# A decoder step's first modulation group in four pairs of output columns, interleaved with the first four projection units

**Profiler page.** The page is one execution under the profiler, slowest core; times in us unless marked ns, Lnnn a source line. Parts: engine busy times, 40 slices in busy tenths (PEclk is TensorE's granted clock), DMA queues, the critical chain, the costliest instruction groups (busy, mean ns, idle before and its releaser), DMA issues.

```text
span 1875.2 us, 25089 instructions
## 1 busy us (share of the span) xinstructions
PE 1792.2 (96%) x10228; PEld 1493.0 (80%) x10228; DVE 1423.5 (76%) x1695; ACT 1091.5 (58%) x1089; POOL 78.8 (4%) x70
## 2 busy tenths in 40 slices
PE   5998999999999998998999999999999999999997
PEld 2996676999998976767888888888888888888875
DVE  3866858555448758688888888888888888888986
ACT  3855333333327744427677677676767767767753
POOL 0100000000000000002000000000000000000440
PEclk7999999999999999998999999999999999999999
DMA  9746446543366453157999999999999999999981
GB/s 376 267 142 215 147 164 225 225 158 114 129 213 262 147 204 123 63 180 322 392 368 375 370 367 377 369 378 361 372 380 370 371 368 373 375 359 368 408 314 47
DMA packets 97368, 522.10 MB, mean 278 GB/s; under 512 B 8704, under 2 KB 9120, under 8 KB 45920
## 3 DMA queue, kind: packets, MB, share of 16 engines
q1 hardware_dynamic: 90336, 489.62, 69.1%
q0 software_dynamic: 6912, 30.81, 4.3%
HBM read 501.19 MB, written 19.21 MB: 278 GB/s over the span
## 4 chain that ended last, share of the span: by engine, by line
PE 76%; DVE 14%; ACT 4%; DMA 3%; issue 1%; POOL 1%; SPq 1%; DVEq 0%; ACTq 0%; POOLq 0%
PE bank L740 73%; DVE wlo L490 3%; DVE work L1935 1%; PE bank L1272 1%; DMA work<-y_rows,taken_at 1%; ACT L1419 1%; ACT whi L484 1%; ACT work L1419 1%; DMA raw<-in_ada 1%; DMA raw<-in_w_in 1%; SPq L613 1%; DVE hT L1839 1%; PE bank L995 1%; DVE work L1936 1%; DVE work L2272 0%
## 5 line engine op out<-in xcount | busy, mean ns | idle before, releaser
L490 DVE TENSOR_TENSOR wlo<-raw,whi 128x2048 fp32r<-128x2048 f32 (+1 forms) x412 | 920.4, 2275 | 185.7 <-ACT whi L484 184.3
L484 ACT ACTIVATE whi<-raw 128x2048 fp32r<-128x2048 f32 (+1 forms) x412 | 759.4, 1889 | 82.4 <-PE bank L740 71.4
L740 PE MATMUL bank<-whi,hg_high 128*128 128x512 f32 x896 | 362.7, 405 | 0.9 <-DVE wlo L490 0.9
L740 PE MATMUL bank<-whi,hg_low 128*128 128x512 f32 x896 | 356.2, 398 | 0.0
L740 PE MATMUL bank<-wlo,hg_high 128*128 128x512 f32 x896 | 355.8, 397 | 0.0
L740 PE MATMUL bank<-hh,whi 128*128 128x320 f32 x944 | 297.9, 316 | 15.6 <-DVE hl L1865 5.0
L740 PE MATMUL bank<-hh,wlo 128*128 128x320 f32 x944 | 292.7, 310 | 0.0
L740 PE MATMUL bank<-hl,whi 128*128 128x320 f32 x944 | 292.5, 310 | 0.0
L1419 ACT ACTIVATE work<-bank 128x512 f32<-128x512 f32 (+5 forms) x199 | 90.7, 481 | 200.7 <-PE bank L740 179.7
L740 PEld LDWEIGHTS bank<-hh,whi 128*128 128x128 f32 x944 | 178.9, 189 | 35.3 <-issue 24.0
L740 PEld LDWEIGHTS bank<-whi,hg_low 128*128 128x128 f32 x896 | 169.8, 190 | 41.3
(11 more groups left out here) (293 smaller groups left out, 1757.1 us busy)
## 6 DMA issues: line engine op xcount, KB each, us to landing
raw<-in_moe SPq DMA_DIRECT2D x336, 1024.0 KB, 5.2
raw<-in_ada SPq DMA_DIRECT2D x56, 1024.0 KB, 5.3
raw<-in_w_in SPq DMA_DIRECT2D x30, 1024.0 KB, 8.6
raw<-in_gu SPq DMA_DIRECT2D x22, 1024.0 KB, 4.9
raw<-in_down SPq DMA_DIRECT2D x16, 704.0 KB, 4.1
raw<-in_w_out SPq DMA_DIRECT2D x8, 1024.0 KB, 4.9
x_rows<-work POOLq DMA_DIRECT2D x8, 512.0 KB, 9.3
work<-in_s_gdn POOLq DMA_DIRECT2D x2, 2048.0 KB, 12.7
```

Source lines behind the costliest of these rows:

```text
L484: ac.activation(whi[:, part(n), 0:width(n)], raw[:, slot, 0:width(n)], ACT.Copy).then_inc(S("w_high"), 1)
L490: ve.tensor_tensor(wlo[:, slot, 0:width(n)], raw[:, slot, 0:width(n)], whi[:, part(n), 0:width(n)], ALU.subtract).then_inc(S("w_low"), 1)
L740: return pe.matmul(out, lhsT, rhs, start=start, stop=stop, **k)
```

**Starting point.**

| | before |
|---|---|
| time, median of 3 (us) | 1878.77 (1876.19 to 1879.17) |
| profiled execution: time / span (us) | 1877.02 / 1875.2 |
| mean granted TensorE clock | 0.981 |
| TensorE busy | 1792.2 us, 96% |
| VectorE busy | 1423.5 us, 76% |
| ScalarE busy | 1091.5 us, 58% |
| bytes moved | 522.10 MB, mean 278 GB/s |

**Reference program.**

```python
def trunk(x, c, s_gla, s_gdn, s_conv):
    cs = jax.nn.silu(c)
    for l in range(DEPTH):                                   # DEPTH = 2, D_MODEL = 1024
        mod = (cs @ w_ada[l] + b_ada[l])[:, None, :]         # 1024 x 6144
        sh1, sc1, gt1, sh2, sc2, gt2 = jnp.split(mod, 6, axis=-1)
        h = rmsnorm(x, norm_mix[l]) * (1 + sc1) + sh1
        mix, sa, sb, sc_ = mixer(h, ...)                     # begins with proj = h @ w_in
        x = x + gt1 * mix
        h = rmsnorm(x, norm_ffn[l]) * (1 + sc2) + sh2
        x = x + gt2 * (swiglu(h, ...) if l % 2 == 0 else moe(h, ...))
```

**Patch.** Group 0 is cut by output columns and not by input rows alone: pair j is fetched as two 1 MB chunks (`half`), each holding four of the eight row tiles for the 256 shift columns and the 256 scale columns that tiles 2j and 2j+1 of the norm need. The four row tiles of a chunk go to the four 32-row strips of one bank, so each pair's bank holds four partial sums per column; a matmul with a constant 0/1 matrix (`fold`) turns them and adds them up. With pair j its two tiles of the norm, their parts, and the corresponding two of eight accumulation steps of projection units 0 to 3 can run. The ring takes chunks 0 to 3, two weight slots, chunks 4 to 7. The input x is fetched ahead of the ring. ScalarE makes its parts of weight slot 0 behind pair 0's eviction and of slot 1 behind pair 0's tiles, VectorE in like manner.

```diff
--- before.py
+++ after.py
...
 
-    yield from ada(0, *range(KD - 1))
-    yield from weights(AT_IN[0], 1)
-    yield from ada(0, KD - 1)
-    yield from weights(AT_IN[0] + 1, H_IN - 1)
+    yield from ada(0, 0, 1, 2, 3)
+    yield from weights(AT_IN[0], 2)
+    yield from ada(0, 4, 5, 6, 7)
+    yield from weights(AT_IN[0] + 2, H_IN - 2)
     yield from ada(1, *range(KD))
     yield from ada(2, *range(KD))
...
+    put(f, CF, "fold", (i % 32 == j)[:, 0:NC_])
...
             sp.dma_start(cf[:, :], A["cf"]).then_inc(S("const_in"), 16)
+            sp.dma_start(xT[:], A["xT"]).then_inc(S("x_in"), 16)
...
+                elif what[1] == 0:
+                    pair, half = what[2] // 2, what[2] % 2
+                    first = 2 * (pair // 2) + half
+                    columns = A["ada"][first:first + 5:4, :, :].rearrange("s p (r c) -> p r s c", r=4)
+                    columns = columns[:, :, :, (pair % 2) * 2 * P:(pair % 2 + 1) * 2 * P]
+                    sp.dma_start(raw[:, at % SLOTS, :].rearrange("p (r s c) -> p r s c", r=4, s=2), columns)\
+                      .then_inc(landed[at % SLOTS], 16)
                 else:
                     _, x, k = what
                     chunks = A["ada"][8 * x + k // 4:8 * x + 8:2, :, (k % 4) * CH:(k % 4 + 1) * CH]
                     sp.dma_start(v3(raw[:, at % SLOTS, :], 4), chunks.rearrange("g p c -> p g c")).then_inc(landed[at % SLOTS], 16)
-                if what == ("ada", 0, 3):
-                    sp.dma_start(xT[:], A["xT"]).then_inc(S("x_in"), 16)
                 if what == ("w", 2):
                     sp.dma_start(CBF, A["cb"]).then_inc(S("late_in"), 16)
                     sp.dma_start(wrt[:, :, :], A["wrt"]).then_inc(S("late_in"), 16)
...
+            def ada_pair(j):
+
+                for half in range(2):
+                    slot, value = place("ada", 0, 2 * j + half)
+                    pe.wait_ge(landed[slot], value)
+                    if j and half == 0:
+                        pe.wait_ge(S("ada_rows"), j)
+                    for q in range(4):
+                        k = 4 * half + q
+                        ins = mm(B[4][32 * q:32 * q + 32, :], small[:, k * NC_:k * NC_ + 32],
+                                 raw[:, slot, q * CH:(q + 1) * CH], half == 0, half == 1)
+                    ins.then_inc(S("ada_mm"), 1)
+
+            def fold_pair(j):
+
+                pe.wait_ge(S("ada_rows"), j + 1)
+                if j:
+                    pe.wait_ge(S("ada_done"), j)
+                for b in range(4):
+                    ins = mm(B[5][:, b * NC_:(b + 1) * NC_], AROW[0][:, b * P:(b + 1) * P], cst("fold"), True, True)
+                ins.then_inc(S("ada_turned"), 1)
+
+            def project_pair(j):
+
+                for u in range(4):
+                    n = AT_IN[0] + u // 2
+                    split_in(pe, n)
+                    wh, wl = (v3(x, KD) for x in parts(n))
+                    c = slice((u % 2) * P, (u % 2 + 1) * P)
+                    for k in (2 * j, 2 * j + 1):
+                        if u == 0:
+                            after(pe, "hl_in", 0, k + 1)
+                        mm3(PBANK[u][:, 0:T], wh[:, k, c], wl[:, k, c], hh[:, k, :], hl[:, k, :], k == 0, False)
+
+            for j in range(KD):
+                sum_squares(1, hT, j)
+            for j in (0, 1):
+                ada_pair(j)
+                fold_pair(j)
+            for j in (2, 3):
+                project_pair(j - 2)
+                ada_pair(j)
+                fold_pair(j)
+            project_pair(2)
             for l in range(DEPTH):
-                if l == 0:
-                    for j in range(KD):
-                        sum_squares(1, hT, j)
-                    ada(0, 4, 5, 6, 7)
-                    ada_turn(0)
...
-                    for k in range(KD):
+                    for k in range(KD) if l or u > 3 else (6, 7):
...
+            def ada_pair_rows(j):
+
+                ac.wait_ge(S("ada_mm"), 2 * j + 2)
+                if j:
+                    ac.wait_ge(S("ada_turned"), j)
+                act(AROW[0], B[4][:, :], ACT.Copy).then_inc(S("ada_rows"), 1)
+
+            def first_norm():
+
+                for j in range(4):
+                    ada_pair_rows(j)
+                    if j == 0:
+                        high.to(AT_IN[0])
+                    for k in (2 * j, 2 * j + 1):
+                        ac.wait_ge(S("hx_norm"), k + 1)
+                        act(hh[:, k, 0:TP], hT[:, k, 0:TP], ACT.Identity, bias=md(0)[:, k, 0:1]).then_inc(S("hh"), 1)
+                    pair = slice(2 * j, 2 * j + 2)
+                    ac.wait_ge(S("hs_norm"), j + 1)
+                    act(hh[:, pair, TP:], hT[:, pair, TP:], ACT.Copy).then_inc(S("hh_sample"), 1)
+                    if j == 0:
+                        high.to(AT_IN[0] + 1)
...
+            def ada_pair_add(j):
+
+                ve.wait_ge(S("ada_turned"), j + 1)
+                pair = slice(2 * j, 2 * j + 2)
+                sums = mod[:, 0:16, :].rearrange("p (s j) n -> p s j n", s=2)[:, :, pair, :]
+                folded = B[5][:, 0:4 * NC_].rearrange("p (s j n) -> p s j n", s=2, j=2)
+                do(tt(sums, folded, last(v3(bada[:, 0:16], 2)[:, :, pair], NC_), ALU.add), "ada_done")
+                do(stt(md(8)[:, pair, :], md(8)[:, pair, :], 1.0, last(col("nm0")[:, pair], NC_), ALU.add, ALU.mult))
+
+            def first_norm():
+
+                A_, B_ = md(8), md(0)
+                hs = hT[:, :, TP:].rearrange("p k (s u) -> p k s u", s=NSEQ)
+                ve.wait_ge(S("ss_norm"), 1)
+                do(ts(rv[:, :], B[0][:, 0:T], 1.0 / D, EPS, ALU.mult, ALU.add), "var_norm")
+                refine(("norm", 1), rs[:, :], rv[:, :], rt[:, :])
+                do(tt(hT[:, :, TP:], xT[:, :, TP:], mid(rs[:, TP:], KD), ALU.mult))
+                for j in range(4):
+                    pair = slice(2 * j, 2 * j + 2)
+                    ada_pair_add(j)
+                    for k in (2 * j, 2 * j + 1):
+                        go(stt(hT[:, k, 0:TP], xT[:, k, 0:TP], A_[:, k, 0:1], rs[:, 0:TP], ALU.mult, ALU.mult), "hx_norm")
+                    do(tt(hs[:, pair], hs[:, pair], last(A_[:, pair, 1:], LSEQ), ALU.mult))
+                    go(tt(hs[:, pair], hs[:, pair], last(B_[:, pair, 1:], LSEQ), ALU.add), "hs_norm")
+                    if j == 0:
+                        low.to(AT_IN[0])
+                    ve.wait_ge(S("hh_sample"), j + 1)
+                    go(tt(hl[:, pair, TP:], hT[:, pair, TP:], hh[:, pair, TP:], ALU.subtract))
+                    for k in (2 * j, 2 * j + 1):
+                        ve.wait_ge(S("hh"), k + 1)
+                        go(stt(hl[:, k, 0:TP], hT[:, k, 0:TP], B_[:, k, 0:1], hh[:, k, 0:TP], ALU.add, ALU.subtract), "hl_in")
+                    if j == 0:
+                        low.to(AT_IN[0] + 1)
+                low.to(AT_IN[0] + 2)
```

More of the change, by code:

```diff
@@ L167 @@
 N_CF = _pack(CF, [("ident", P), ("ones", P), ("tri", P), ("tri_s", TS), ("strict", P), ("seq", NSEQ), ("block", TS), ("seq4", NSEQ // 2), ("eps", 1),
-                  ("first_row", NE), ("limit", NE), ("first_taken", NE), ("first_more", NE)])
+                  ("first_row", NE), ("limit", NE), ("first_taken", NE), ("first_more", NE), ("fold", NC_)])
 CB = {}
@@ L636, in _ @@
                         sp.dma_start(expert_rows(YMORE, e * (MAXPASS - 1) + (r - 1)), YE).then_inc(S("e_out_again"), 16)
-            sp.wait_ge(S("hs_norm"), 10)
+            sp.wait_ge(S("hs_norm"), 12)
             for first, n in ((0, 2), (2, 2), (4, 2), (6, 1), (7, 1)):
@@ L791, in ada @@
                     slot, value = place("ada", x, k)
-                    if k == 0 and x:
-                        pe.wait_ge(S("ada_done"), x)
+                    if k == 0:
+                        pe.wait_ge(S("ada_done"), x + 3)
                     pe.wait_ge(landed[slot], value)
@@ L800, in ada_turn @@
             def ada_turn(x):
-                pe.wait_ge(S("ada_rows"), x + 1)
+                pe.wait_ge(S("ada_rows"), x + 4)
                 for j in range(4):
@@ L805, in ada_turn @@
                 ins.then_inc(S("ada_turned"), 1)
-            ada(0, 0, 1, 2, 3)
-            for l in range(DEPTH):
-                if l == 0:
-                    for j in range(KD):
-                        sum_squares(1, hT, j)
-                    ada(0, 4, 5, 6, 7)
-                    ada_turn(0)
+            def ada_pair(j):
[36 more added lines that the diff above has]
+            project_pair(2)
+            for l in range(DEPTH):
                 for u in range(UNITS):
@@ L1215, in _ @@
                 if k in (0, 2):
-                    pe.wait_ge(S("hs_norm"), 4 * DEPTH - 1 + k // 2)
+                    pe.wait_ge(S("hs_norm"), 4 * DEPTH + 1 + k // 2)
                 ins = mm(B[0][0:NE, 0:T], wrt[:, k, :], hT[:, k, :], k == 0, k == KD - 1)
@@ L1451, in norm @@
             def norm(t, shift, parts, seeded=False):
-                if t == 1:
-                    rsqrt_seed(("norm", t))
```

(24 more changed lines are left out.)

**Effect.** Run time stayed within half a per cent, up by 0.27%.

| | before | after |
|---|---|---|
| time, median of 14 (us) | 1876.76 | 1882.49 (1880.34 to 1884.13) |
| ratio to before, 95% interval | | 1.0027 (1.0020 to 1.0034) |
| profiled execution: time / span (us) | 1877.02 / 1875.2 | 1881.89 / 1880.1 |

The change makes the program slower by 0.27%, about 5.1 us.

What follows compares the result with a forecast made beforehand. Fetching was taken to set the pace at the front, with TensorE's own work as a second floor. Against 55.6 us for four units it expected about 2.8 us gained: 1878.8 - 2.8 = 1876.0 us, range 1870.5 to 1882.5.

Steps and rivals of the forecast that it cites:

- its last: Whole program: the front's gain of about 2.8 us comes straight off the old time, 1878.8 - 2.8 = 1876.0 us.
- The gain should last, since TensorE is filled behind it: After the first four units: about 2.8 us gained stays, as TensorE is filled from there with queues at 387 GB/s.
- The 55.6: Front, before the change: the time in us at which the first four units' 96 matmuls were taken to end.
- two floors: End of the first four units: two lower bounds, 47 to 50 us from fetching and 51 to 58 from TensorE.
- the one of 47 to 50 us: Front: last chunk near 37 us, then modulation 1.9, eviction 0.6, fold and table about 1, parts 3, matmuls 3.6 or 6.4.
- the other: Front, TensorE's own work: start near 29.5, projections 14 to 25 us, modulation 4, waits some 4, giving 51 to 58.
- The last chunk's landing: Front fetches: the last modulation chunk lands about 1 MB later, near 37 us instead of 33.9.
- the strongest contrary case: Front: 1 KB pieces a quarter slower (5 us), lower clock, four units near 60, 1883 us; slower by over 0.2%: chance 0.17.

**Why the prediction was wrong.**

The forecast was a gain of 2.8 us, from 1878.8 to 1876.0; measured was a loss of 5.1 us (ratio 1.0027, interval 1.0020 to 1.0034). That 1882.49 us still lies under the range's end of 1882.5 is luck: nothing in the range stood for what made the loss.

- **Main cause: an address, not in the forecast at all.** The change adds nine columns of constants. They move the large SBUF region, which holds the stationary operands of the expert stage, by 32 bytes, off a multiple of 64, and the expert stage's 128x512 matmuls then start 234.17 ns apart instead of 233.29. With the nine columns alone the old kernel took 1.0017 of its time (1.0007 to 1.0028), with 32 empty bytes in front of the region alone 1.0020 (1.0010 to 1.0029), with sixteen columns, which move it by 64 bytes, 0.9995 (0.9986 to 1.0005); with the changed order of work at the old addresses 1.0003 (0.9993 to 1.0013). Of 5.1 us, 3.2 to 3.8 are this. The step of the forecast that failed is its last: it took the gain at the front straight off the old time and put the change in the other 1,800 us at nothing, without a reason.
- **"The gain should last, since TensorE is filled behind it": failed.** That was the step that failed within the front. It rested on the stretch from 60 to 70 us. The forecast compared when TensorE ends the first four units: 55.6 us before, about 53 expected. The 55.6 was misread: three units and 72 matmuls end there, and four end at 60.6. After the change the four end at 56.9, so TensorE's lead was 3.7 us, larger than the 2.8 forecast, and was lost all the same. But a row of starts 147 ns apart says only that TensorE has work, not that it sets the end. In the chain of waits between 48 and 112 us, before, VectorE's splits and two lines of its convolutions alone are 60% (56% after), and no line of TensorE is among the twelve largest; this stood in the trace before. VectorE reached the convolution stage 1.41 us later (55.27 against 53.86). TensorE then spent its lead waiting: between 90 and 110 us it was busy for 15.5 us instead of 19.1, and its unit 17 ended 1.4 us late. How late the front is varies: in five executions with the old front VectorE got there at 53.1 to 54.2 us, in two with the new one at 55.3 and 56.2, about 2.1 us between the means. What of this lag reaches the program's end is not shown: at the old addresses the changed kernel took 0.6 us more, with bounds of -1.3 and 2.4.
- **Why VectorE is late.** Its last low part of the norm is done near 51.2 us instead of 47.0, and the third weight slot's parts were queued behind it. Before, the parts of slots 1 and 2 were made in a row from 48.29 on; after, slots 0 and 1 were split early, but VectorE was idle for 5.5 and 3.9 us between pairs, waiting for TensorE, and slot 2 was still last. With all four units advancing together, units 0 and 1, of which VectorE's next stage needs unit 1 early, were also complete later: at 52.4 and 53.2 us instead of 48.1 and 51.6. With slot 2's parts made in one of these gaps, VectorE's work from there to 190 us ran 1.7 us earlier in the trace, and what it then waited for was unit 1's result.
- **Each pair waits behind the projections of an earlier one.** Pairs 2 and 3 come 7.25 us apart (36.89 and 44.14): 1.9 us of modulation, 0.7 of waiting for the eviction, 1.0 for the fold, 3.6 of projections. Of the forecast's two floors, the one of 47 to 50 us let pair 3 follow the landing of its chunk; the other added "some 4 of waits" to TensorE's work and gave 51 to 58. (Its own terms, a start at 29.5, 14 to 25 of projections, 4 and 4, add up to 51.5 to 62.5; the four units ended at 56.9, inside it.) Pair 3 followed the projections, 5.1 us behind that landing. An order with pair 3 ahead of the second set of projections was not tried.
- **The last chunk's landing: right in kind, too small.** Expected near 37 us, by the trace 39.0. The first four chunks landed 3.0 us apart (13.1, 16.1, 19.1, 22.0) where they had come 2.7 apart (9.4, 12.1, 14.8, 17.5). The two weight slots fetched in among them landed 2.5 and 2.6 us after what came before. The cost is 0.3 us a megabyte, 2.4 us over eight chunks, half of what the strongest contrary case assumed. The packets show the same: a piece of 1 KB held its DMA engine for 51 ns in the mean after the change, one of 2 KB for 90 ns before it, so two small ones take 14% longer than a large one. "DMA: Bandwidth & Descriptors" of the Trainium skill (Specifications) gives 512 B as the least transfer for line rate. The trace doesn't bear that out for these loads: chunks in pieces of 1 KB still came about a tenth slower than in pieces of 2 KB.
- **The contrary case came out near in time and was wrong in its reasons.** It gave 1883 us, for slow pieces and a clock held low by broken-up projections. The pieces cost half of its 5 us, and the clock rose earlier, not later: the granted level went from 1.2 to 2.4 GHz at 35.3 us, about 4 us behind the first projection, instead of at 47.6. It stayed up through the pairs. The four units ended at 56.9 us, not near 60.
- **A pause of the fetches: seen, not shown to cost.** Between 44 and 54 us the queues moved 23 GB/s, while unit 1's last accumulation step, which frees the first weight slot of the ring, now comes near 53 us. From 54 to 89 us they moved 398 GB/s, where they had moved 254. No run isolates it. The address (3.2 to 3.8 us) and the front's lag (1.4 us in the profiled executions), if that lasts, add up to 4.6 to 5.2 of the 5.1 us and leave it no share.

**What to carry to other kernels.**

A change that adds a few columns to an early tile changes the address of everything behind it. Compare the addresses modulo 64 bytes, and when an untouched stage drifts steadily, take the added bytes alone into the old kernel. When work is cut into pieces that alternate between engines, ask for each engine when it reaches its next stage, and not only when TensorE is done; and put pending work into the gaps that the alternation makes. A lead or a lag of 1 to 2 us at the front of one execution is not yet a difference in time: other stretches vary as much between executions.

**What the runs showed of the hardware.**

- With the region at a multiple of 64 bytes, the expert stage's 128x512 matmuls start 233.3 ns apart (four kernels: 233.28 to 233.33); with it 32 bytes off they start 234.2 ns apart (four kernels: 234.16 to 234.17). Of these matmuls' operands only the stationary one lies in the region; the moving one never moved. The projections, whose stationary operand lies outside the region and whose moving one is in it, keep 146.7 ns either way. That points to the stationary operand's address, but no run moved `hg` and `act` apart from the rest of the region, so this is not shown by itself, and why stays open.
- A packet of 1 KB from device memory to SBUF held its DMA engine for 51 ns, one of 2 KB for 90 ns (means of the modulation chunks' packets, after and before). No run changes the size of the pieces alone.
- "SBUF — State Buffer" of the Trainium skill (Operand start alignment) asks only for a multiple of the element size and says of its own measurements that they are about legality, not speed. The runs here agree with the first, since 4-byte elements ran at both addresses, and add a price: 0.4% of a stage full of matmuls when the region is 32 bytes off a multiple of 64.
